# A two-layer trunk on one core: the order of work at the start and at the expert routing

## The edit

x is loaded in two halves of its columns, ahead of all else on SyncE's queue; the identity and the gains are loaded from ScalarE's queue. Unit 1 is split in two halves, both parts of the low half on VectorE, and TensorE waits for each half where it uses it. The scaled copy of h for the gather is made on ScalarE, behind the copy of the router's scores, and no longer on VectorE. `keep_warm` transposes the identity into a bank that is free: 12 times at the start, 6, 10 and 5 times around the routing. VectorE makes the low parts of the first expert's tokens between its two splits, ahead of the gates, and TensorE's first expert block waits for them chunk by chunk.

```diff
@@ -91,6 +91,7 @@
 TURNS = MOE_BLOCKS // 2 + 1
 TOKENS_TURN = 8
 FLAG_READ = FB
+HALVED = 1
 RING_PRE = 3
 RING = 8
 SPLIT = 4
@@ -175,6 +176,11 @@
 def dve_part(words):
 
     return (words * 22 // 32) // 8 * 8
+
+
+def pool_parts(n):
+
+    return n - (n > HALVED)
 
 
 class Count:
...
@@ -463,9 +470,9 @@
 
         @block.sync
         def _(sp):
-            sp.dma_start(ident, consts[:, 0:P]).then_inc(ident_landed, 16)
-            sp.dma_start(gains[:, :], gain_cols).then_inc(gains_landed, 16)
-            sp.dma_start(h[:, :, :], x[0].rearrange("(t p) d -> p t d", p=P)).then_inc(x_landed, 16)
+            for c in range(2):
+                cols = slice(c * HALF, (c + 1) * HALF)
+                sp.dma_start(h[:, :, cols], x[0, :, cols].rearrange("(t p) d -> p t d", p=P)).then_inc(x_landed[c], 16)
 
             def load(u):
                 words = words_of(u)
@@ -477,7 +484,7 @@
 
                 sp.wait_ge(lo_made_dve, n)
                 if n <= PRE:
-                    sp.wait_ge(lo_made_pool, n)
+                    sp.wait_ge(lo_made_pool, pool_parts(n))
 
             for u in range(RING_PRE):
                 if u == 2:
@@ -532,7 +539,12 @@
                 act.wait_ge(landed[s], 16 * n)
                 if u >= SPLIT:
                     act.wait_ge(used, u - (SPLIT - 1))
-                nc.scalar.activation(w_hi[:, u % SPLIT, 0:words], raw_at(s, words), ACT.Copy).then_inc(hi_made, 1)
+                first = 0
+                if u == HALVED:
+                    first = UNIT // 2
+                    nc.scalar.activation(w_hi[:, u, 0:first], raw_at(s, first), ACT.Copy).then_inc(half_hi, 1)
+                nc.scalar.activation(w_hi[:, u % SPLIT, first:words], raw[:, s * UNIT + first:s * UNIT + words],
+                                     ACT.Copy).then_inc(hi_made, 1)
 
             fetched = [0]
 
@@ -629,6 +641,13 @@
                         act.wait_ge(used, first + 1)
                         width = WIDTH[BLOCKS[b][0]]
                         nc.scalar.activation(tailT[0:width, :], ps[0:width, bank_of(b, 0), 0:SEQ], ACT.Copy).then_inc(tail_copied, 1)
+                        if b == B_ROUTER:
+                            norm(3)
+                            act.wait_ge(rstd_made, 4)
+                            for t in range(T):
+                                nc.scalar.activation(xhat[:, t, :], h[:, t, :], ACT.Copy,
+                                                     scale=rstd[:, 6 + t:7 + t]).then_inc(xhat_made, 1)
+                            fetch_table(ACT.Exp)
                         if b == 0:
                             hi(AHEAD - 1)
                             fetch_table(ACT.Exp)
@@ -649,11 +668,9 @@
                             square_quarter(t, 1)
                     if s:
                         spread(s, (2, 3))
-                    if b in NORM_BEHIND:
+                    if b in NORM_BEHIND and b not in BEFORE_ROUTING:
                         act.wait_ge(*evict_of(b, T - 1))
                         norm(NORM_BEHIND[b])
-                        if b in BEFORE_ROUTING:
-                            fetch_table(ACT.Exp)
                     if b not in BEFORE_ATTENTION + BEFORE_ROUTING + (3,):
                         use(last)
                     if b == 3:
@@ -703,6 +720,8 @@
                     if spread_round(n) is not None:
                         spread((SPREAD_A, SPREAD_B)[k], [spread_round(n)])
 
+            act.dma_start(ident, consts[:, 0:P]).then_inc(ident_landed, 16)
+            act.dma_start(gains[:, :], gain_cols).then_inc(gains_landed, 16)
             act.wait_ge(ident_landed, 16)
             fetch_table(ACT.Sqrt)
             spread(0, (0, 1))
@@ -710,7 +729,8 @@
             spread(0, (2, 3))
             for u in range(1, AHEAD - 1):
                 hi(u)
-            act.wait_ge(x_landed, 16)
+            for c in range(2):
+                act.wait_ge(x_landed[c], 16)
             norm(0)
             blocks(B_A)
             attention(0)
@@ -874,10 +894,16 @@
             def lo(u):
                 words = words_of(u)
                 s, _ = raw_slot(u)
-                n = dve_part(words) if u < PRE else words
+                n = dve_part(words) if u < PRE and u != HALVED else words
+                first = 0
+                if u == HALVED:
+                    first = UNIT // 2
+                    dve.wait_ge(half_hi, 1)
+                    nc.vector.tensor_tensor(w_lo[:, u, 0:first], raw_at(s, first), w_hi[:, u, 0:first].bitcast(F32),
+                                            ALU.subtract).then_inc(half_lo, 1)
                 dve.wait_ge(hi_made, u + 1)
-                nc.vector.tensor_tensor(w_lo[:, u % SPLIT, 0:n], raw_at(s, n), w_hi[:, u % SPLIT, 0:n].bitcast(F32),
-                                        ALU.subtract).then_inc(lo_made_dve, 1)
+                nc.vector.tensor_tensor(w_lo[:, u % SPLIT, first:n], raw[:, s * UNIT + first:s * UNIT + n],
+                                        w_hi[:, u % SPLIT, first:n].bitcast(F32), ALU.subtract).then_inc(lo_made_dve, 1)
 
             def norm(n):
                 c = 2 * n
@@ -890,11 +916,6 @@
                 dve.wait_ge(std_made, n + 1)
                 nc.vector.reciprocal(rstd[:, c:c + 2], std[:, c:c + 2]).then_inc(rstd_made, 1)
                 dve.wait_ge(rstd_made, n + 1)
-                if n == 3:
-
-                    for t in range(T):
-                        nc.vector.tensor_scalar(xhat[:, t, :], h[:, t, :], rstd[:, c + t:c + t + 1], None,
-                                                ALU.mult).then_inc(xhat_made, 1)
 
             def spread(s, rounds=range(KC // 2)):
 
@@ -1293,11 +1314,13 @@
                         lo_moe(m)
                 if not second:
                     pick_tokens(e0)
+                    lo(units_of(BEFORE_ROUTING[0])[-1] + AHEAD)
+                    tokens_out(e0)
                     gates()
                     overflow_flag()
-                    for b in BEFORE_ROUTING:
-                        lo(units_of(b)[-1] + AHEAD)
-                tokens_out(e0)
+                    lo(units_of(BEFORE_ROUTING[1])[-1] + AHEAD)
+                else:
+                    tokens_out(e0)
                 for n in range(n0, n0 + MOE_BLOCKS):
                     e, b = divmod(n, FB)
                     last = e == e0 + EXPERTS - 1
@@ -1362,7 +1385,7 @@
                                         w_hi[:, i, n:words].bitcast(F32), ALU.subtract).then_inc(lo_made_pool, 1)
 
             def lo(u):
-                if u < PRE:
+                if u < PRE and u != HALVED:
                     pool.wait_ge(hi_made, u + 1)
                     lo_part(u % SPLIT, raw_slot(u)[0], words_of(u))
 
@@ -1394,7 +1417,7 @@
                 if b == B_Q[0]:
 
                     pool.wait_ge(pv_done, HEADS)
-                    pool.wait_ge(lo_made_pool, DENSE_U + AHEAD)
+                    pool.wait_ge(lo_made_pool, pool_parts(DENSE_U + AHEAD))
                     nc.gpsimd.memset(qT[HD:HD + 1, :, :], 1.0).then_inc(ones_made, 1)
                     pool.wait_ge(ones_made, 1)
                     nc.gpsimd.memset(qT_high[0:1, :, :], 1.0).then_inc(ones_made, 1)
@@ -1467,8 +1490,11 @@
                 return pe.matmul(dst, xl, wh, start=False, stop=last)
 
             def split_of(u):
-                pe.wait_ge(lo_made_dve, u + 1)
-                pe.wait_ge(lo_made_pool, u + 1)
+                if u == HALVED:
+                    pe.wait_ge(half_lo, 1)
+                else:
+                    pe.wait_ge(lo_made_dve, u + 1)
+                    pe.wait_ge(lo_made_pool, pool_parts(u + 1))
                 return w_hi[:, u % SPLIT, :], w_lo[:, u % SPLIT, :]
 
             def spread(s, rounds=range(KC // 2)):
@@ -1476,8 +1502,8 @@
                 src = xhat if s in (SPREAD_A, SPREAD_B) else h
                 for j in rounds:
 
-                    if s == 0 and j == 0:
-                        pe.wait_ge(x_landed, 16)
+                    if s == 0 and j % 2 == 0:
+                        pe.wait_ge(x_landed[j // 2], 16)
                     elif s in (SPREAD_A, SPREAD_B):
                         pe.wait_ge(head_out, HEADS * (s == SPREAD_B) + 2 * (j + 1))
                     if j >= 2 and spread_bank(s, j) == spread_bank(s, j - 2):
@@ -1505,6 +1531,11 @@
                         if t == T - 1:
                             mm.then_inc(spread_turned, 1)
 
+            def keep_warm(bank, times):
+
+                for _ in range(times):
+                    pe.transpose(ps[:, bank, 0:P], ident, ident)
+
             def project_tail(b, s=None):
 
                 width = WIDTH[BLOCKS[b][0]]
@@ -1541,6 +1572,8 @@
                             c = i * chunks + k
                             if s is not None and t == 0:
                                 pe.wait_ge(spread_lo, KC * s + c + 1)
+                            if u == HALVED and t == 0 and k == chunks // 2:
+                                pe.wait_ge(lo_made_dve, HALVED + 1)
```

(15 more changed lines are left out.)

## The computation

```python
def rms_norm(x, g):
    y = x * lax.rsqrt(jnp.mean(x * x, axis=-1, keepdims=True) + RMS_EPS)
    return y * g

def moe_swiglu(x, w_router, w_gate_up, w_down):
    logits = x @ w_router
    top_vals, top_idx = lax.top_k(logits, 2)
    gates = jax.nn.softmax(top_vals, axis=-1)
    combine = jnp.sum(jax.nn.one_hot(top_idx, 8) * gates[..., None], axis=-2)
    out = jnp.zeros_like(x)
    for e in range(8):
        out = out + combine[..., e:e + 1] * swiglu(x, w_gate_up[e], w_down[e])
    return out

h = x                                                   # (1, 256, 1024)
h = h + mixer_a(rms_norm(h, a_norm), a_w_in, a_w_out)    # sparse attention
h = h + swiglu(rms_norm(h, ffn_norm[0]), dense_w_gate_up, dense_w_down)
k, v, f = shared_kv(h, kv_norm, w_kv, b_f)
h = h + mixer_b(rms_norm(h, b_norm), b_w_q, b_w_out, k, v, f)
h = h + moe_swiglu(rms_norm(h, ffn_norm[1]), moe_router, moe_w_gate_up, moe_w_down)
out = rms_norm(h, final_norm)
```

## Baseline

| | before |
|---|---|
| median of the runs | 1262.31 us |
| the profiled execution: its own time / its span | 1264.02 us / 1262.2 us |
| TensorE (PE) busy | 1229.8 us, 97% |
| VectorE (DVE) busy | 944.0 us, 75% |
| ScalarE (ACT) busy | 841.1 us, 67% |
| GpSimd (POOL) busy | 235.0 us, 19% |
| DMA, mean over the span | 295 GB/s |
| chain that ended last | PE 93%, ACT 3%, DVE 2%, issue 1% |
| TensorE's share and clock, first of 40 slices | 6 tenths, clock 9 tenths |
| the same, slices 15 and 16 (about 442 to 505 us) | 9 and 7 tenths, clock 8 and 8 tenths |

### Its profile

One profiled execution on the slowest core, in us unless ns is written; L12 is line 12 of the kernel. 1 busy time (PEld: TensorE's weight loads), 2 busy tenths in 40 slices (PEclk: granted clock), 3 DMA queues, 4 the chain that ended last, 5 costly groups with the idle time before them and its releaser, 6 DMA issues.

```text
span 1262.2 us, 16174 instructions
## 1 busy us (share of the span) xinstructions
PE 1229.8 (97%) x5838; PEld 1020.2 (81%) x5838; DVE 944.0 (75%) x1060; ACT 841.1 (67%) x853; POOL 235.0 (19%) x118
## 2 busy tenths in 40 slices
PE   6999999999999997999999999999999999999996
PEld 5888888888888886888888888888888888888885
DVE  5697553333454556999889889889889989889896
ACT  5537554444367655777777777777777777777775
POOL 5572255555434210200000000000000000000010
PEclk9999999999999988999999999999999999999998
DMA  7443469655434209899999999999999999999990
GB/s 273 159 167 118 155 246 305 212 200 184 165 120 167 103 1 379 307 424 422 404 382 365 400 394 344 408 389 349 415 383 350 408 385 376 382 374 358 409 366 36
DMA packets 55245, 371.80 MB, mean 295 GB/s; under 512 B 6512, under 2 KB 6784, under 8 KB 12800
## 3 DMA queue, kind: packets, MB, share of 16 engines
q1 hardware_dynamic: 51968, 359.21, 74.5%
q0 software_dynamic: 3168, 11.54, 2.2%
q10 hardware_dynamic: 32, 0.02, 0.0%
HBM read 355.52 MB, written 15.20 MB: 294 GB/s over the span
## 4 chain that ended last, share of the span: by engine, by line
PE 93%; ACT 3%; DVE 2%; issue 1%; DMA 0%; POOL 0%; SPq 0%; ACTq 0%; DVEq 0%
PE ps L1465 28%; PE ps L1467 28%; PE ps L1466 28%; PE ps L1608 2%; PE ps L1780 2%; ACT w_hi L535 1%; PE ps L1618 1%; PE ps L1571 1%; PE ps L1488 1%; PE ps L1754 0%; PE ps L1632 0%; PE ps L1631 0%; ACT x_hi L568 0%; PE ps L1630 0%; PE ps L1670 0%
## 5 line engine op out<-in xcount | busy, mean ns | idle before, releaser
L1167 DVE TENSOR_TENSOR w_lo<-raw,w_hi 128x2048 fp32r<-128x2048 f32 x261 | 594.9, 2291 | 70.2 <-ACT w_hi L766 69.8
L766 ACT ACTIVATE w_hi<-raw 128x2048 fp32r<-128x2048 f32 x261 | 499.0, 1919 | 74.2 <-PE ps L1467 73.9
L1465 PE MATMUL ps<-w_hi,x_hi 128*128 128x512 f32 x1152 | 459.0, 398 | 4.0 <-POOL w_lo L1361 2.3
L1467 PE MATMUL ps<-w_hi,x_lo 128*128 128x512 f32 x1152 | 451.5, 392 | 0.0
L1466 PE MATMUL ps<-w_lo,x_hi 128*128 128x512 f32 x1152 | 450.7, 391 | 0.0
L1465 PEld LDWEIGHTS ps<-w_hi,x_hi 128*128 128x128 f32 x1152 | 217.9, 189 | 47.7 <-issue 3.1
L1467 PEld LDWEIGHTS ps<-w_hi,x_lo 128*128 128x128 f32 x1152 | 217.5, 189 | 46.7
L1466 PEld LDWEIGHTS ps<-w_lo,x_hi 128*128 128x128 f32 x1152 | 218.2, 189 | 43.4
L1361 POOL TENSOR_TENSOR w_lo<-raw,w_hi 128x640 fp32r<-128x640 f32 (+2 forms) x70 | 176.8, 2529 | 254.2 <-ACT w_hi L535 254.1
L879 DVE TENSOR_TENSOR w_lo<-raw,w_hi 128x1408 fp32r<-128x1408 f32 (+3 forms) x73 | 134.0, 1843 | 108.7 <-ACT w_hi L535 108.7
L535 ACT ACTIVATE w_hi<-raw 128x2048 fp32r<-128x2048 f32 (+2 forms) x73 | 133.9, 1851 | 62.3 <-PE ps L1467 39.6
(11 more groups left out here) (205 smaller groups left out, 757.6 us busy)
## 6 DMA issues: line engine op xcount, KB each, us to landing
raw<-moe_stream SPq DMA_DIRECT2D x264, 1024.0 KB, 7.5
raw<-pre_stream SPq DMA_DIRECT2D x67, 1024.0 KB, 4.9
xs<-y_sb SPq DMA_DIRECT2D x16, 512.0 KB, 8.6
xhat<-xs POOLq DMA_DIRECT2D x7, 512.0 KB, 13.0
ys<-y_sb POOLq DMA_DIRECT2D x7, 512.0 KB, 8.7
h<-x SPq DMA_DIRECT2D x1, 1024.0 KB, 4.8
out<-xhat SPq DMA_DIRECT2D x4, 256.0 KB, 3.3
cst<-consts SPq DMA_DIRECT2D x1, 600.0 KB, 9.0
```

Source lines behind the costliest of these rows:

```text
L766: nc.scalar.activation(w_hi[:, (PRE + m) % SPLIT, :], raw_at(s, UNIT), ACT.Copy).then_inc(hi_made, 1)
L1167: nc.vector.tensor_tensor(w_lo[:, i, :], raw_at(s, UNIT), w_hi[:, i, :].bitcast(F32), ALU.subtract).then_inc(lo_made_dve, 1)
L1465: pe.matmul(dst, xh, wh, start=first, stop=False)
L1467: return pe.matmul(dst, xl, wh, start=False, stop=last)
```

## Expected

The prediction took TensorE, 97% busy, to bound the kernel, so only its idle time or clock could be won. Its terms summed as 1262.3 - 4.8 - 0.3 = 1257.2 us, range 1253.5 to 1261.3.

## Measured

The kernel needs nearly the same time, 0.18% less.

The change takes 2.75 us off the median: 1259.49 us (1258.23 to 1261.25) against 1262.24 us (1260.87 to 1264.26), 20 runs each; the ratio is 0.9982, with a 95% interval of 0.9975 to 0.9988, which is 2.3 us (1.5 to 3.2).

What follows compares the result with a forecast made beforehand.

Steps and rivals of the forecast that it cites:

- -4.8 us at the start: Kernel start: 4.5 us of TensorE idle time and 1.6 us of clock won, about 1.3 us given back; -4.8 us.
- -0.3 us at the routing: Routing: experts start about 2.5 us sooner, but TensorE waits for VectorE in the first expert blocks, losing most; -0.3 us.
- faster by over 0.2%: Whole kernel: outcome given chance 0.77, against 0.17 for within 0.2% and 0.06 for slower.
- x first: Kernel start: x first in its queue lands its first half about 2 us sooner, everything behind it 1 to 2 us.
- The halved unit: First wide unit: halved and off GpSimd, TensorE runs from the tail projection straight into it near 12 us, full clock.
- The second wide unit: Unit after the first wide one: still needs ScalarE's norm ahead of its split, should give back about 1.3 us.
- The way to a slower end: Start gains nothing as x lands no sooner; VectorE's backlog idles TensorE 2.5 us, clock falls; about +4 us, 1266 us.

## Afterwards

### Why the prediction was right in its direction and too high in its size

**The sum.** 5.1 us were forecast, -4.8 us at the start and -0.3 us at the routing, and 2.75 us came, 1259.49 us within the range. The two terms were off in opposite directions, and by luck the errors partly cancel: with the start of the change alone the kernel took 1.90 us less than before, with the routing alone 1.09 us less. The prediction gave 0.77 to "faster by over 0.2%"; the medians differ by 0.22% and the ratio gives 0.18% (0.12 to 0.25), so the result lies on that line. The main cause of the gain is the halved first wide unit with its low half on VectorE alone: put into the kernel before by itself, it took 1.57 us off (1260.82 for 1262.39 us, ratio 0.9987, 0.9978 to 0.9996) and moved the second wide unit from 23.81 to 21.50 us. At TensorE's first transposition of eight, some 40 us into the kernel, it leads by 1.9 us in its trace (38.52 for 40.41 us), and the whole change by 2.8 us in its own.

**x first: the step that failed.** The prediction put x ahead of all else in its queue, let this early load carry everything behind it 1 to 2 us forward and put TensorE into the first wide unit near 12 us; it started at 13.51 us. Of the 4.5 us of idle time counted there, TensorE's wait for GpSimd was 2.29 us; the other 2.2 us had to come from x, and only 0.65 us came (16.45 - 13.51 - 2.29). Two things stood between. The twelve fillers stand in front of x and wait for the identity, which now comes from ScalarE's queue beside x: it landed at 3.77 us in one trace and at 4.57 us in another, 2.7 us in the kernel before (1.9 us behind its issue at 0.77 us), so that x was first used at 6.59 and 7.39 us, against 6.60 before. In the second of these, with the start of the change alone, the lead at the first transposition of eight was 1.7 us, no more than the halving alone gave; with the fillers left out it was 2.9 us and with the identity loaded ahead of x 3.1 us, so x gives something where these don't hold it. And with the fillers taken out, x was used at 4.92 us, but ScalarE then waited for the weights, and the high part of the first wide unit began at 10.64 us for 11.31 us before. At most 0.7 us was to be had there. DMA already moved 420 GB/s from 8 to 12 us before the change, its engines busy throughout, so loading x first seems to change the order of these bytes and hardly when the last of them lands; that is a reading, as no run loads less.

**The halved unit.** The mechanism held: with the first wide unit split in two halves and its low part taken from GpSimd, TensorE no longer waits 2.29 us for GpSimd's 2.97 us, and it starts the unit 2.9 us sooner in the profiled execution, not the 4.5 us forecast. The fall of the clock behind the old gap (0.57 from 16 to 20 us) is gone in it. The norm behind it is quicker too: VectorE's operation on two columns took 0.98 us beside GpSimd's and takes 0.17 us without it. No run separates the halves from leaving GpSimd out. With this part put in alone, both low halves were ready at 15.26 us, before TensorE came at 15.84 us, so there the halves themselves were not what counted; an undivided split without GpSimd would have been ready at about 15.9 us (an estimate from three rows: 11.67 us, ScalarE's 1.95 us and VectorE's 2.29 us for 2,048 columns).

**The second wide unit.** The prediction had it give back about 1.3 us, and in the changed kernel TensorE waited 1.29 us for VectorE's low part. But it was read as a deduction from a large lead, where it is the bound. The chain to this unit is the first split, ScalarE's norm, the second split and VectorE's 3.0 us. Before the change it ended at 21.76 us, and TensorE, held up in the first wide unit, came only at 23.81 us. In the changed kernel the chain ended at 20.58 us and TensorE started at 20.63 us. So of the 3.2 us in that execution about 2.0 us are that TensorE no longer comes late, and 1.2 us the chain's own; with the start alone the chain ended at 21.60 us and with the halving alone at 21.41 us, only 0.16 and 0.35 us sooner than before. What TensorE wins ahead of the chain it waits for: without fillers the first wide unit started 1.05 us later than in the changed kernel, and the second still 0.22 us sooner.

**The routing.** The prediction saw the experts start 2.5 us sooner and VectorE, nearly full there, take most of the lead back. That is the mechanism: the first expert product came 2.9 us sooner behind the router with the routing alone, and at the first transposition of expert products TensorE waited 1.76 us for VectorE. The term was too small: sized at 0.3 us, it measured 1.1 us in time, with an interval that still holds both 0.3 us and nothing (ratio 0.9983 to 1.0001), and 1.1 to 1.6 us in the traces, which decide it (28.6 to 28.9 us from the router's fifth chunk to that transposition in three kernels with the old routing, 27.3 to 27.5 us in five with the new). TensorE kept about half of its lead: VectorE had more room than was counted. Whether the fillers, the copy on ScalarE or the new order on VectorE carries it was not tried apart.

**The clock in the first expert block.** The low clock after the router is gone, but a new idle stretch of 1.89 us before the first expert product is followed by 3.2 us at half clock. It looks like a loss of 1.6 us and is not: with 14 more transpositions in that stretch the clock stayed full, TensorE waited 1.72 us for VectorE in place of 0.34 us, and the time was the same (ratio to before 0.9979 against 0.9982). By the distance from the router the slow clock cost 0.2 us at most. So time at a lower clock does not stand directly in the span where another engine's list sets the pace, though that was said ahead of the prediction.

**The way to a slower end.** It did not come. The prediction's road to 1266 us was that x lands no sooner, the start gains nothing, and VectorE's backlog idles TensorE. x was used no sooner, but the halving gained without it, and VectorE's backlog took only part of the lead at the routing.

### What to carry to other kernels

Before a load is moved to the front, see what else its consumer needs: a small operand from another queue, a filler ahead of it in program order, and the transfers that now queue behind it. Where the lists of other engines are the bound, a filler that keeps TensorE's clock buys little (0.2 us at most here, for 3.2 us at half clock), and one that waits for a late operand holds up what stands behind it (x from 4.92 to 6.59 us here). And where single executions of one kernel spread over 3 us, a pair of traces can show twice the gain: compare a stretch in which nothing was changed before the difference is given to the change.

### What the runs showed of the hardware

The same stretch of unchanged code took 443.5 to 446.7 us in eight traces. The difference stands in the low clock around the two attentions: counted as length times the share of the clock that is missing, it is 5.1 us in the three traces with 446.6 to 446.7 us, 3.4 us in the four with 445.1 to 445.3 and 1.7 us in the one with 443.5. At the second attention TensorE was at the lower of its two levels (1.2 of 2.4 GHz) for about 7 us in the trace before and 3 us in that after, at the same idle times ahead of it (1.07 and 0.59 us in each). What decides the length was not tried.

Fillers don't hold the clock for certain. With the same twelve at the start, one execution went through the narrow projection at full clock behind 2.00 us of idle time, and another, behind 1.92 us, had a mean clock of 0.73 from 12 to 16 us. In the two kernels without fillers at the start that went slowly through it, the page's clock nevertheless reads 1.00 there: the durations tell it, 0.42 us for a product that takes 0.28.

At the lower level a product of 512 columns starts 0.43 us after the one before it, at the higher 0.227 us (0.68 us for three). The Trainium skill, in "TensorE: Matmul & The Clock Gate", section "Wait — 56ns, not 53.3ns?", has 426.7 ns and 215.7 ns from start to start for 512 columns; the trace agrees with the first and is some 5% above the second.

VectorE's subtraction of 1,408 columns took 3.03 us where GpSimd's, 1.57 us long, had begun 0.03 us before it, and 1.63 us in the kernel before, where VectorE began first and GpSimd's took 2.97 us. The Trainium skill, in "SBUF — State Buffer", section "SBUF: two separate sides", calls the port pair that the two share an "exclusive lock", "not a bandwidth split", whoever starts first keeping it for the whole instruction; the trace agrees, as 1.57 and 1.63 us add up to about what the later one took.

The identity, 64 KB, landed 1.8 to 2.0 us after its issue at the head of SyncE's queue, in four traces, and 2.8 to 3.8 us after it from ScalarE's queue, while x was loaded from SyncE's, in four others.
